# Native fp32 for two branch units and four output units, with a new order from the mix to FFN2

### What does this kernel compute?

```python
x = x + 0.5 * swiglu_ffn(rms_norm(x, ffn1_norm), ffn1_w_up, ffn1_w_down)
h = rms_norm(x, mix_norm)
u_conv, qkv, mq, g_logits = split(h @ w_in)
y_conv = conv_module(u_conv, ...) # ends in silu(layer_norm(v)) @ conv_w_pw  [512 x 1024]
y_att  = chunked_attention(...)   # ends in o @ att_w_o                      [512 x 1024]
y_mem  = memory_attention(...)    # ends in o @ mem_w_o                      [512 x 1024]
gates = sigmoid(g_logits + b_gate).reshape(B, S, 3, D)
y = gates[:, :, 0] * y_conv + gates[:, :, 1] * y_att + gates[:, :, 2] * y_mem
x = x + y @ w_out                                                          # [1024 x 1024]
x = x + 0.5 * swiglu_ffn(rms_norm(x, ffn2_norm), ffn2_w_up, ffn2_w_down)
return rms_norm(x, final_norm)
```

### What does the change do?

Six units are no longer cut: the last branch (the convolution's second half, two units) and four of the eight w_out units. TensorE multiplies them as native fp32, with `ct` and the first half of the transposed `y` as uncut operands, straight from the raw slots, which it then holds until it has used them. The second half of `y` is still cut. The branches are taken in another order, with the convolution's second half last; the w_out units for the first 512 output columns are done with the fifth unit (before: the sixth). The up units of FFN2's first two groups are taken in turns, two and two. The `w_lo` cuts of the mix stage stand ahead of the gating instead of behind the earlier half of it, and those of the output units and of FFN2's first units are placed anew in the lists of VectorE and ScalarE. (One hunk that only declares the semaphore `yt_done` is left out.)

```diff
--- before.py
+++ after.py
@@ -148,16 +148,21 @@
 ITEMS = MEM_ITEMS + HEADS
 
 CONV_BRANCH, ATT_BRANCH, MEM_BRANCH = 0, 1, 2
-MIX = tuple((b, c) for c in range(2) for b in (CONV_BRANCH, MEM_BRANCH, ATT_BRANCH))
+MIX = ((CONV_BRANCH, 0), (MEM_BRANCH, 0), (ATT_BRANCH, 0), (MEM_BRANCH, 1), (ATT_BRANCH, 1), (CONV_BRANCH, 1))
 GATE_BANK = (1, 2, 0, 1, 2, 0)
 MIX_BANK = (1, 2, 0, 3, 4, 5)
 V_BANK = (4, 5, 6, 7, 0)
 
-OUT_ORDER = ((0, 0), (0, 1), (1, 0), (1, 1), (0, 2), (0, 3), (1, 2), (1, 3))
+OUT_ORDER = ((0, 0), (0, 1), (1, 0), (0, 2), (0, 3), (1, 2), (1, 3), (1, 1))
 
 
 def up_unit(base, g, s):
     return base + (s if g == 0 else 6 * g - 2 + s)
+
+
+def up2_unit(g, s):
+
+    return U_FFN2 + 4 * (s // 2) + 2 * g + s % 2 if g < 2 else up_unit(U_FFN2, g, s)
 
 
 def down_unit(base, g, c):
@@ -213,14 +218,19 @@
             + sum(raw_slot(v)[0] == raw_slot(u)[0] for v in range(u + 1)))
 
 
+
+
+PLAIN = {*range(U_CONV, U_Q), U_OUT - 2, U_OUT - 1, U_OUT, U_OUT + 1, U_OUT + 2, U_OUT + 7}
+
+
 def is_cut(u):
 
-    return not U_CONV <= u < U_Q
+    return u not in PLAIN
 
 
 def cut_before(u):
 
-    return u - CUT - (U_Q - U_CONV) if U_Q <= u < U_Q + CUT else u - CUT
+    return next(v for v in range(u - CUT, -1, -CUT) if is_cut(v))
 
 
 def lo_count(u):
@@ -357,7 +367,8 @@
         vals = hid_regions[0]()("vals", [P, LT, BANK])
         keys = hid_regions[1]()("keys", [P, PAIRS, LOC])
         into = hid_regions[1]()
-        yt_hi, yt_lo = into("yt_hi", [P, KT, P], F32R), into("yt_lo", [P, KT, P], F32R)
+        yt = into("yt", [P, KT // 2, P])
+        yt_hi, yt_lo = into("yt_hi", [P, KT // 2, P], F32R), into("yt_lo", [P, KT // 2, P], F32R)
         into = hid_regions[0]()
         y, y_part, h2 = into("y", [P, D]), into("y_part", [P, BANK]), into("h2", [P, D])
         junk = hid_regions[0]()("junk", [P, D])
@@ -999,6 +1011,13 @@
                                               pt[m % 2][:, :, s * P:(s + 1) * P], start=s == 0, stop=s == LT - 1)
                 mm.then_inc(pv_done, 1)
 
+            def turn_y(c):
+                pe.wait_ge(y_done, 3 * c + 3)
+                for i in range(4):
+                    k = 4 * c + i
+                    mm = nc.tensor.transpose(bank(6 + c)[:, i * P:(i + 1) * P], y[:, k * P:(k + 1) * P], ident[:])
+                mm.then_inc(y_turned, 1)
+
             def branch(i):
 
                 operand = {CONV_BRANCH: (ct_hi, ct_lo), MEM_BRANCH: (om_hi, om_lo), ATT_BRANCH: (o_hi, o_lo)}[MIX[i][0]]
@@ -1006,11 +1025,23 @@
 
                     pe.wait_ge(logits_done, 4 + i)
                 for j in range(2):
+                    if i == 4 and j == 1:
+                        turn_y(0)
                     u = U_MIX + 2 * i + j
                     lo_wait(pe, u)
                     for k in range(2):
                         mm = step(bank(MIX_BANK[i]), both(*operand, ALL, 2 * j + k), weight(u, k * BANK, BANK),
                                   j == 0 and k == 0, j == 1 and k == 1)
+                    mm.then_inc(w_used, 1)
+
+            def last_branch():
+
+                for j in range(2):
+                    u = U_OUT - 2 + j
+                    pe.wait_ge(w_loaded[raw_slot(u)[0]], 16 * raw_count(u))
+                    for k in range(2):
+                        mm = nc.tensor.matmul(bank(MIX_BANK[5]), ct[:, 2 * j + k, :], raw(u)[:, k, :],
+                                              start=j == 0 and k == 0, stop=j == 1 and k == 1)
                     mm.then_inc(w_used, 1)
 
             for n in range(ITEMS + 1):
@@ -1034,17 +1065,7 @@
             branch(2)
             branch(3)
             branch(4)
-
-
-            def turn_y(c):
-                pe.wait_ge(y_done, 3 * c + 3)
-                for i in range(4):
-                    k = 4 * c + i
-                    mm = nc.tensor.transpose(bank(6 + c)[:, i * P:(i + 1) * P], y[:, k * P:(k + 1) * P], ident[:])
-                mm.then_inc(y_turned, 1)
-
-            turn_y(0)
-            branch(5)
+            last_branch()
 
             def turn_res(c):
                 pe.wait_ge(h2_done, c + 1)
@@ -1055,18 +1076,24 @@
 
             for n, (c, j) in enumerate(OUT_ORDER):
                 if n == 0:
-                    pe.wait_ge(yt_lo_done, 1)
+                    pe.wait_ge(yt_done, 1)
                 elif n == 2:
                     turn_y(1)
-                elif n == 4:
-                    pe.wait_ge(yt_lo_done, 2)
-                elif n == 7:
+                elif n == 3:
+                    pe.wait_ge(yt_lo_done, 1)
+                elif n == 6:
                     turn_res(0)
                 u = U_OUT + n
-                lo_wait(pe, u)
-                for i in range(2):
-                    k = 2 * j + i
-                    mm = step(bank(c), both(yt_hi, yt_lo, ALL, k), weight(u, i * BANK, BANK), k == 0, k == KT - 1)
+                if is_cut(u):
+                    lo_wait(pe, u)
+                    for i in range(2):
+                        mm = step(bank(c), both(yt_hi, yt_lo, ALL, 2 * j + i - KT // 2), weight(u, i * BANK, BANK),
+                                  False, (c, j, i) == (0, 3, 1))
+                else:
+                    pe.wait_ge(w_loaded[raw_slot(u)[0]], 16 * raw_count(u))
+                    for i in range(2):
+                        mm = nc.tensor.matmul(bank(c), yt[:, 2 * j + i, :], raw(u)[:, i, :],
+                                              start=j == 0 and i == 0, stop=n == 7 and i == 1)
                 mm.then_inc(w_used, 1)
 
 
@@ -1077,7 +1104,7 @@
                     elif g >= 2 and j == 0:
 
                         pe.wait_ge(prod2_done, g - 1)
-                    u = up_unit(U_FFN2, g, j)
+                    u = up2_unit(g, j)
                     lo_wait(pe, u)
                     for i in range(2):
                         k = 2 * j + i
@@ -1106,15 +1133,18 @@
                                   g == 0 and i == 0, g == GROUPS - 1 and i == 1)
                     mm.then_inc(w_used, 1)
 
-            up2(0, range(1))
+            up2(0, range(2))
             turn_res(1)
-            up2(0, range(1, 4))
+            up2(1, range(2))
+            up2(0, range(2, 4))
             for g in range(GROUPS):
-                if g + 1 < GROUPS:
+                if 0 < g < GROUPS - 1:
                     up2(g + 1, range(2))
+                elif g == 0:
+                    up2(1, range(2, 3))
                 if g < GROUPS - 1:
                     turn_hidden(g)
-                    up2(g + 1, range(2, 4))
+                    up2(g + 1, range(2 if g > 0 else 3, 4))
                 down2(g)
 
 
@@ -1455,14 +1485,12 @@
                 nc.scalar.activation(gates[:, gate_cols(i)], gates[:, gate_cols(i)], ACT.Sigmoid).then_inc(sig_done, 1)
 
 
-            def round_y(c):
-                act.wait_ge(y_turned, c + 1)
-                copy(yt_hi[:, 4 * c:4 * c + 4, :].rearrange("p k c -> p (k c)"), bank(6 + c), yt_hi_done)
-
-            split_hi(U_MIX + 9 + CUT)
-            round_y(0)
-            split_hi(U_OUT + 2 + CUT)
-            round_y(1)
+            split_hi(U_OUT + 4)
+            act.wait_ge(y_turned, 1)
+            copy(yt[:].rearrange("p k c -> p (k c)"), bank(6), yt_done)
+            split_hi(U_FFN2 - 1)
+            act.wait_ge(y_turned, 2)
+            copy(yt_hi[:].rearrange("p k c -> p (k c)"), bank(7), yt_hi_done)
 
 
             def own_square(n, c):
@@ -1482,15 +1510,14 @@
                 act.wait_ge(h2_turned, c + 1)
                 copy(h2t_hi[:, 4 * c:4 * c + 4, :].rearrange("p k c -> p (k c)"), bank(4 + c), h2t_hi_done)
 
-            split_hi(U_OUT + 5 + CUT)
             load_table(ACT.Sqrt)
-            split_hi(U_OUT + 6 + CUT)
+            split_hi(U_FFN2 + 2)
             round_own(0)
             own_square(0, 0)
-            split_hi(U_OUT + 8 + CUT)
+            split_hi(U_FFN2 + CUT)
+            own_square(0, 1)
+            split_hi(U_FFN2 + 1 + CUT)
             round_own(1)
-            split_hi(U_FFN2 + 1 + CUT)
-            own_square(0, 1)
             own_deviation(0)
             split_hi(U_FFN2 + 2 + CUT)
             load_table(ACT.Silu)
@@ -1506,9 +1533,9 @@
 
             for g in range(GROUPS):
                 if g >= 1:
-                    split_hi(up_unit(U_FFN2, g, 1) + CUT)
+                    split_hi(up2_unit(g, 1 if g > 1 else 2) + CUT)
                     round_hidden(g - 1)
-                after(up_unit(U_FFN2, g, 3))
+                after(up2_unit(g, 3))
                 if g >= 2:
                     act.wait_ge(prod2_done, g - 1)
                 if g == 0:
@@ -1923,26 +1950,24 @@
                     dve.wait_ge(y_part_done, i - i // 3)
                     nc.vector.tensor_tensor(y[:, s], y[:, s], y_part[:], ALU.add).then_inc(y_done, 1)
 
-            def cut_y(c):
-                dve.wait_ge(yt_hi_done, c + 1)
-                s = slice(4 * c, 4 * c + 4)
-                cut(yt_lo[:, s, :].rearrange("p k c -> p (k c)"), bank(6 + c),
```

(38 more changed lines are left out.)

### Where does the old version spend its time?

The page is one execution under the profiler, slowest core; times in us unless marked ns, Lnnn a source line. Parts: engine busy times, 40 slices in busy tenths (PEclk is TensorE's granted clock), DMA queues, the critical chain, the costliest instruction groups (busy, mean ns, idle before and its releaser), DMA issues.

```text
span 770.6 us, 11912 instructions; the slowest of 8 cores (769.2 to 770.6 us)
## 1 busy us (share of the span) xinstructions
PE 751.6 (98%) x4426; PEld 684.8 (89%) x4426; DVE 644.7 (84%) x892; ACT 403.7 (52%) x637; POOL 319.0 (41%) x220
## 2 busy tenths in 40 slices
PE   7999899999999999999999999999999998899996
PEld 5789899999999999999999998999877776688885
DVE  4889779998989898989896689699468889999996
ACT  3543463444443434343434355552356677887885
POOL 0347887968686868686868500100001200000000
PEclk9999999999999999999999999999999999999999
DMA  8257040404040404040403394792049899899991
GB/s 270 89 187 220 4 137 29 146 20 141 24 137 28 138 28 137 28 137 30 137 28 126 88 290 143 251 324 88 27 149 293 290 295 289 265 317 324 324 329 40
DMA packets 41697, 122.29 MB, mean 159 GB/s; under 512 B 3880, under 2 KB 4008, under 8 KB 41384
## 3 DMA queue, kind: packets, MB, share of 16 engines
q1 hardware_dynamic: 38304, 111.95, 45.4%
q10 hardware_dynamic: 3336, 9.59, 3.9%
HBM read 121.00 MB, written 3.15 MB: 161 GB/s over the span
## 4 chain that ended last, share of the span: by engine, by line
PE 75%; DVE 15%; issue 4%; ACT 4%; DMA 1%; POOL 0%; SPq 0%; ACTq 0%; DVEq 0%
PE ps L662 23%; PE ps L664 23%; PE ps L663 23%; DVE w_lo L485 6%; PE ps L848 2%; PE ps L718 2%; ACT w_hi L1135 2%; DMA x<-x_in 1%; DVE x L1716 1%; DVE sums_a L1594 1%; DVE s_lo L543 1%; DVE probs L1862 1%; DVE row_sums L1609 1%; ACT probs L1408 0%; POOL f_lo L549 0%
## 5 line engine op out<-in xcount | busy, mean ns | idle before, releaser
L662 PE MATMUL ps<-s_hi,f_hi 128*128 128x320 f32 x560 | 173.8, 310 | 2.1 <-DVE x L1716 2.1
L663 PE MATMUL ps<-s_lo,f_hi 128*128 128x320 f32 x560 | 173.4, 310 | 0.0
L664 PE MATMUL ps<-s_hi,f_lo 128*128 128x320 f32 x560 | 173.3, 309 | 0.0
L549 POOL TENSOR_TENSOR f_lo<-w_raw,f_hi 128x512 fp32r<-128x512 f32 x84 | 122.6, 1471 | 25.0 <-ACT f_hi L1144 25.0
L662 PE MATMUL ps<-hid_hi,f_hi 128*128 128x320 f32 x352 | 109.5, 311 | 0.3 <-DVE x L1716 0.2
L664 PE MATMUL ps<-hid_hi,f_lo 128*128 128x320 f32 x352 | 108.6, 309 | 0.0
L663 PE MATMUL ps<-hid_lo,f_hi 128*128 128x320 f32 x352 | 108.6, 309 | 0.0
L662 PEld LDWEIGHTS ps<-s_hi,f_hi 128*128 128x128 f32 x560 | 105.7, 189 | 2.5 <-DVE x L1716 2.4
L663 PEld LDWEIGHTS ps<-s_lo,f_hi 128*128 128x128 f32 x560 | 105.7, 189 | 0.1
L664 PEld LDWEIGHTS ps<-s_hi,f_lo 128*128 128x128 f32 x560 | 105.7, 189 | 0.0
L485 DVE TENSOR_TENSOR w_lo<-w_raw,w_hi 128x1024 fp32r<-128x1024 f32 x80 | 97.9, 1245 | 5.2 <-ACT w_hi L1135 3.9
(11 more groups left out here) (224 smaller groups left out, 1546.7 us busy)
## 6 DMA issues: line engine op xcount, KB each, us to landing
w_raw<-weights SPq DMA_DIRECT2D x153, 512.0 KB, 5.7
w_wide<-weights SPq DMA_DIRECT2D x54, 512.0 KB, 7.5
x<-x_in SPq DMA_DIRECT2D x8, 320.0 KB, 8.3
bias_rows<-rel_ext ACTq DMA_DIRECT2D x1, 2560.0 KB
bias<-bias_rows ACTq DMA_DIRECT2D x8, 320.0 KB, 6.3
gates<-b_gate ACTq DMA_DIRECT2D x1, 1536.0 KB, 10.5
mem_tok<-mem_in ACTq DMA_DIRECT2D x1, 1024.0 KB, 5.0
w_raw<-weights SPq DMA_DIRECT2D x2, 256.0 KB, 6.5
```

The lines of the kernel that those rows point to most:

```text
L549: nc.gpsimd.tensor_tensor(f_lo[:, f_slot(p), :], whole_piece(p)[0], f_hi[:, f_slot(p), :].bitcast(F32), ALU.subtract).then_inc(f_lo_done, 1)
L662: nc.tensor.matmul(dst, sh, mh, start=start, stop=False)
L663: nc.tensor.matmul(dst, sh, ml, start=False, stop=False)
L664: return nc.tensor.matmul(dst, sl, mh, start=False, stop=stop)
```

### How long did it take before?

| | before |
|---|---|
| median of 3 runs | 773.6 us (773.15 to 774.09) |
| profiled execution, its own time | 772.43 us |
| span of its slowest core (core 5) | 770.6 us |
| spans of the 8 cores | 769.2 to 770.6 us |
| TensorE matmul busy | 751.6 us (98%) |
| VectorE busy | 644.7 us (84%) |
| ScalarE busy | 403.7 us (52%) |
| HBM read | 121.00 MB, 161 GB/s over the span |

### Faster or slower?

The kernel needs nearly the same time, 0.17% less.

The change made the kernel faster by about 1.3 us: 772.45 us median (18 runs) against 773.76 us, ratio 0.9983, 95% interval 0.9975 to 0.9992. Some runs fall in a slower state, in which the cores of one die run longer at a lower granted clock; the ratio leaves them out, and so do all times further down (here 772.28 us against 773.60 us). The forecast was 769.8 us, range 767.8 to 772.0.

A forecast was written before the change was run, and what follows sets the result against it. The prediction took VectorE as the limit holding up TensorE between the mix and FFN2. 3.1 us of TensorE work saved plus 0.7 us of idle time regained made 3.8 us, so 773.6 - 3.8 = 769.8 us, range 767.8 to 772.0.

The forecast's parts named there:

- VectorE was the limit: Between the mix and FFN2, 640 to 680 us: VectorE holds TensorE up, leaving it 4.4 us idle; six low parts removed relieve VectorE by 7.0 us.
- the price of a native unit: Mix and output units: an uncut unit of two 512-column products takes TensorE an estimated 0.88 us, against 1.40 us cut.
- The term of -3.1 us: Six native units take 6 x 0.52 = 3.1 us off TensorE, all on the path that sets the end.
- waits that come back: TensorE, 640 to 680 us: of its 4.4 us idle, only some 0.7 us is regained.
- 1.5 us of wait on the low part of y's second half: Output stage: two low parts (2.3 us) precede that cut, one 0.9 us native unit covers it, so TensorE waits about 1.5 us.
- The other two waits that the prediction named: y's first half complete only after two more low parts; FFN2's first hidden product transposed after one unit of cover, not two; unsized.
- nothing changes behind 680 us: After 680 us the kernel stays as it was, and the saving is kept as long as the transfers keep ahead.
- The fear that the slots held by uncut units would make transfers late: Raw slots come free only after TensorE, so transfers fall behind in FFN2; slower case, 775.2 us, chance of slower 0.07.
- The 775.2 us: Time of the slower case: transfers fall behind in FFN2 and new waits on y and the hidden product eat the rest; chance 0.07.

### Why was the prediction wrong: native units cost TensorE time instead of saving it?

One stretch, from the first memory-branch matmul to the first matmul on FFN2's hidden product, holds the difference (medians of eight cores). The work column is the difference in TensorE's own matmul time for the six units; the last column is what remains: waits, and what a wait costs beyond its idle time.

| kernel | stretch, us | against before | TensorE's work | the rest |
|---|---|---|---|---|
| before | 45.1 | | | |
| the change | 44.0 | -1.1 | 6 x (1.72 - 1.40) = +1.9 | -3.0 |
| new order, all units cut | 45.0 | -0.1 | 0 | -0.1 |
| native units in the old order | 43.3 | -1.8 | +1.9 | -3.7 |
| the change, one of two matmuls of each native unit left out | 41.8 | -3.3 | 6 x (0.86 - 1.40) = -3.2 | -0.1 |

The waits that the traces name fell by less than the -3.0 us of the change: from 4.2 to 2.2 us. Most of the remaining 1.0 us is that a wait costs more than its idle time: at one of 0.53 us in the kernel before, the next two matmuls started 0.93 and 0.34 us behind the one ahead of them, where the steady step is 0.233 us, so it cost 0.80 us. The kernel before has six such waits, the change three.

- **The main cause: a native unit takes TensorE 1.72 us against 1.40 us for a cut one, so the six units add 1.9 us to TensorE instead of saving 3.1, and what gain there is comes from VectorE, which is rid of six low parts and half of y's cut, some 7.7 us.** With these units alone in native fp32 and the old order the kernel took 771.76 us against 773.50; with the new order alone and all units cut it took 773.54. So the whole gain is that of the native units, and the new order, worth nothing by itself, takes 0.7 us of it back in the stretch (44.0 against 43.3 us).
- **That VectorE was the limit** is read from the trace: the waits that go with the native units alone lie ahead of 660 us, where VectorE was busy 9.93 of 10 us. The native units also take six roundings off ScalarE (busy 403.7 to 397.0 us), and no run relieves one of the two engines without the other; but an engine that is busy 9.93 of 10 us is not waiting for ScalarE.
- **The step that failed is the price of a native unit.** The prediction divided 26.4 us by the 96 matmul records of FFN1's native products and took 0.275 us for one of 320 columns, so 0.88 us for a unit, a saving of 3.1 us on TensorE. The code makes 6 x 8 = 48 calls there: each native matmul leaves two records and takes 0.55 us. Scaled to 512 columns that is 0.88 us for a matmul and 1.76 us for a unit; 1.72 us was measured. The term of -3.1 us is +1.9 us, a miss of 5.0 us. The Trainium skill, "FP8 and Floating Point Precision", section TensorE Precision Notes, says that true fp32 takes four passes through the PE array; the trace agrees nearly, with 0.86 us for a native matmul of 512 columns against 0.233 us for one fp32r pass, 3.7 times. A cut unit needs three fp32r passes.
- **That the kernel got faster, as forecast, is luck in part.** The larger term of the forecast, the work saved on TensorE, had the wrong sign; the smaller one, waits that come back, carried the whole gain.
- **At the price that was assumed, the sum comes out nearly right.** With one of the two matmuls of each native unit left out, so that a unit takes 0.86 us, the kernel took 770.13 us, 3.4 us less than before, against a forecast gain of 3.8 us. The work term was then -3.2 us (forecast: -3.1), and the rest 0.1 us in place of the 0.7 us of waits that were to come back.
- **The waits that come back were put at 0.7 us; in the change the rest came to 3.0 us.** The run with half the matmuls shows this to hang on the same price: VectorE has the same relief there, and the rest is 0.1 us. While TensorE works longer, VectorE's results are more often there in time. The prediction gave 1.5 us of wait on the low part of y's second half, covered by one native unit of 0.9 us. With the unit at 1.72 us that wait does not appear; with the unit cut to 0.86 us it is there, 1.4 us. Of the 5.2 us of matmul time between these two kernels, only 2.2 us come out in the stretch.
- **The other two waits that the prediction named are there**: 0.8 us on y's first half, behind two more low parts, and 0.95 us on the first hidden product, after one unit of cover; on the chain three low parts, 3.50 us, stand right ahead of that product on VectorE. Without FFN2's turns the wait on the hidden product goes and one of 0.7 us on the residual takes its place.
- **That nothing changes behind 680 us held**: from the first to the last matmul on the hidden product it is 83.0 to 83.2 us before and after. The fear that the slots held by uncut units would make transfers late came true in part, but cost nothing: the queue waited 15.3 us for the native units' matmuls, the transfers ran at 0.55 of the time from 650 to 660 us, and they had caught up before a matmul had to wait for them. The 775.2 us that the prediction gave for the case that they fall behind has no sum.
- What stays open: which part of the new order costs the 0.7 us (the turns do not: without them the stretch is 43.9 us), and whether it shows in the time of the whole kernel, where the ratios to the kernel before (0.9983 with the new order, 0.9979 without) have intervals that overlap. In the old order the native branch units fall where two waits on low parts were.

### What carries over to other kernels?

Before a price is taken from a group of records, its count is held against the calls in the code; a native fp32 matmul shows as two records here, and the busy time has to be divided by the calls. Native fp32 is dearer on TensorE than three fp32r passes (1.72 against 1.40 us a unit). Here it paid because the engine that makes the low parts held TensorE up, and it paid more in the old order (1.8 us of the stretch) than in the new one (1.1 us). When the limiting engine is relieved and the waiting engine's work changes as well, work and waits must be added up together: of 5.2 us of matmul time left out of the change, 3.0 us went into waits and what they cost beside.

### What was not expected of the hardware?

A native fp32 matmul of 512 columns is two records, each 0.43 us from the one before; one fp32r pass over the same columns advances in 0.233 us at the same granted clock of 1.00. Cutting into high and low parts with three passes, 0.70 us in all, is therefore the faster form for TensorE itself. A short wait cost TensorE more than its idle time shows: 0.80 us at a recorded wait of 0.53 us. Also, cores that run the same program reach one point, at about 635 us, up to 3.9 us apart in a single execution (632.9 to 636.8 us), which is more than the change is worth; stretches inside one core agree to 0.4 us over eight cores.
